# One gather of 8 KB rows for 75 of 96 lists, and product, gelu, gate and sum list by list

### What does this kernel compute?

```python
u_e = jnp.take(u, idx, axis=0)          # 128 first rows for each token
v_e = jnp.take(v, idx, axis=0)          # 128 second rows for each token
act = jax.nn.gelu(jnp.einsum('ted,td->te', u_e, xc).astype(jnp.float32))
return jnp.einsum('te,ted->td', (gate * act).astype(v_e.dtype), v_e)
```

### What was edited?

A new table `peer_uv` holds for each expert its first and second row side by side, 8 KB. Lists 0 to 20 (`EARLY`) are gathered and looked at as before, products first, sums last. Lists 21 to 95 are gathered once, from the new table. For these VectorE forms the product, ScalarE then takes the gelu of that one column and multiplies it with the gate (`gated_list`), and VectorE adds the second half of the same rows to `sums`. `peer_schedule` writes the events in their new order, `row_rooms` places single rows in any of nine rooms and pairs in rooms (0,1), (2,3), (4,5) or (6,7), the last of which lies in `raw` and is used until unit 50 of the second stage. The two unit buffers that lie where `sums` is are given up at unit 52 of the first stage instead of 127.

```diff
@@ peer_schedule
-            n = 1 if c >= LOOKS and q < LISTS and ((2 * (c - LOOKS) + j) % 5 < 4 if c < GATED - 2 or c >= SPREAD else j == 0) else 0
-            looks[c, j] = list(range(q, q + n))
-            q += n
+            looks[c, j] = []
+            if LOOKS <= c < SPREAD and n < EARLY and ((2 * (c - LOOKS) + j) % 5 < 4 if c < GATED - 2 else j == 0):
+                looks[c, j].append(len(events))
+                events.append((n, DOT))
+                n += 1
+            if c >= SPREAD and (c - SPREAD) % 8 != 7:
+                looks[c, j].append(len(events))
+                events.append((n, (DOT, SUM)[j]))
+                n += j
...
-        n = min(2 * LISTS - q, 1 if k % 11 != 10 else 0)
...
+    rest = [(m, w) for m in range(n, LISTS) for w in (DOT, SUM)] + [(LISTS + i, SUM) for i in range(EARLY)]
+        if rest and k % 7 != 6:
+            looks[k].append(len(events))
+            unit.setdefault(rest[0][0], k)
+            events.append(rest.pop(0))
@@ row_rooms (new)
+        places = [(h, h + 1) for h in (0, 2, 4, 6)] if EARLY <= n < LISTS else [(h,) for h in range(N_ROWS)]
+        if ROW_UNIT.get(n, 0) >= RAW_UNTIL:
+            places = [p for p in places if p[-1] < N_ROWS - IN_RAW]
+        place = min(places, key=lambda p: (max(until[h] for h in p), p))
@@ unit_slots
-        until[s], last[s] = 127, 1
+        until[s], last[s] = 2 * SPREAD - 1, 1
@@ ScalarE
+                def gated_list(n, q):
+                    a = Peer.act[:, n:n + 1]
+                    if n == EARLY:
+                        e.wait_ge(s_lgate, 96 * (l + 1))
+                    e.wait_ge(*looked(l, q))
+                    me.did(e.activation(a, a, ACT.Gelu_apprx_tanh))
+                    me.wait()
+                    e.activation(a, a, ACT.Copy, scale=Peer.gate[:, n:n + 1]).then_inc(s_rgelu, 1)
...
+                        for q in LOOKS_AT[c, j]:
+                            if c >= SPREAD and EVENTS[q][1] == SUM:
+                                gated_list(EVENTS[q][0], q)
...
-                    if k == ALL_LOOKED:
-                        e.wait_ge(*looked(l, LISTS))
-                        e.activation(Peer.act, Peer.act, ACT.Gelu_apprx_tanh).then_inc(s_lgelu, 1)
+                    if k == 0:
+                        e.wait_ge(*looked(l, EARLY))
+                        e.activation(Peer.act[:, 0:EARLY], Peer.act[:, 0:EARLY], ACT.Gelu_apprx_tanh).then_inc(s_lgelu, 1)
                     if k in ahead:
                         hi_to(ahead[k])
+                    for q in LOOKS_AT[k]:
+                        if EVENTS[q][1] == DOT:
+                            gated_list(EVENTS[q][0], q + 1)
@@ VectorE, look(q)
+                    if what == DOT:
+                        e.wait_ge(*rows_landed(l, n))
+                        e.tensor_tensor_reduce(rows[:, 0:UNIT], rows[:, 0:UNIT], copies, 1.0, 0.0, ALU.mult, ALU.add,
+                                               w).then_inc(s_looked, 1)
+                        return
...
+                    if n >= LISTS:
+                        e.wait_ge(*rows_landed(l, n))
+                        second = rows
+                    else:
+                        e.wait_ge(*gelued(l, n))
+                        second = rows[:, UNIT:2 * UNIT]
...
+                        e.scalar_tensor_tensor(out=sums, in0=second, scalar=w, in1=sums, op0=ALU.mult,
                                                op1=ALU.add).then_inc(s_looked, 1)
@@ GpSimd, look_up(l, n)
-                table = A[f"peer_ur{l}"] if q < LISTS else A[f"peer_v{l}"].rearrange("n p d -> (n p) d")
+                table = A[f"peer_ur{l}"] if n < EARLY else A[f"peer_uv{l}"] if n < LISTS else \
+                    A[f"peer_v{l}"].rearrange("n p d -> (n p) d")
+                if ROOM_AFTER[n] >= 0:
+                    e.wait_ge(*looked(l, ROOM_AFTER[n] + 1))
+                e.indirect_dma_start(out=rows_at(n), out_offset=None, in_=table,
                                      in_offset=bass.IndirectOffsetOnAxis(ap=Peer.idx[:, i:i + 1], axis=0)
+                                     ).then_inc(s_row[ROOMS[n][0]], 16)
@@ layouts
+        a[f"peer_uv{l}"] = np.concatenate([v["peer_u"][l], v["peer_v"][l]], 1)
```

More of the change, by code:

```diff
@@ L250, in peer_schedule @@
         tokens.append(4 * max(0, at - 2))
     assert at == GROUPS + 2, at
-    last = None
+    rest = [(m, w) for m in range(n, LISTS) for w in (DOT, SUM)] + [(LISTS + i, SUM) for i in range(EARLY)]
+    unit = {}
     for k in range(128):
-        n = min(2 * LISTS - q, 1 if k % 11 != 10 else 0)
[L255 to L260, removed]
@@ L261, in peer_schedule @@
-    return steps, looks, tokens, gathers, last, later
-SLOTS = [unit_slots(l) for l in range(2)]
-STEPS_AT, LOOKS_AT, TOKENS, GATHERS, ALL_LOOKED, LATER = peer_schedule()
-LOOK_UNIT = {q: k for k in range(128) for q in LOOKS_AT[k]}
+        looks[k] = []
+        if rest and k % 7 != 6:
+            looks[k].append(len(events))
+            unit.setdefault(rest[0][0], k)
+            events.append(rest.pop(0))
+    assert not rest and len(events) == 2 * LISTS
+    return steps, looks, tokens, events, before, unit
@@ new lines, in row_rooms @@
+def row_rooms():
+    rooms, after, until = [], [], [-1] * N_ROWS
+    for n in range(LISTS + EARLY):
+        places = [(h, h + 1) for h in (0, 2, 4, 6)] if EARLY <= n < LISTS else [(h,) for h in range(N_ROWS)]
+        if ROW_UNIT.get(n, 0) >= RAW_UNTIL:
+            places = [p for p in places if p[-1] < N_ROWS - IN_RAW]
+        place = min(places, key=lambda p: (max(until[h] for h in p), p))
+        rooms.append(place)
+        after.append(max(until[h] for h in place))
+        assert after[n] < min(i for i, (m, w) in enumerate(EVENTS) if m == n)
+        for h in place:
+            until[h] = max(i for i, (m, w) in enumerate(EVENTS) if m == n)
+    return rooms, after, max(until[N_ROWS - IN_RAW:]) + 1
@@ L267 @@
+SLOTS = [unit_slots(l) for l in range(2)]
+DOT, SUM = 0, 1
+STEPS_AT, LOOKS_AT, TOKENS, EVENTS, BEFORE, ROW_UNIT = peer_schedule()
+ROOMS, ROOM_AFTER, RAW_FREE = row_rooms()
+GATHERS = [next(n for n, after in enumerate(ROOM_AFTER) if after >= m) - (3 if i < 2 else 0) for i, m in enumerate(BEFORE)]
+IN_FIRST = min(ROW_UNIT)
+LATER = min(n for n in ROW_UNIT if ROW_UNIT[n] >= 58) + 4
 LEAD = 8
@@ L519, in build @@
             copies = several(R, 2, UNIT)
-            rows = several(R, N_ROWS - IN_RAW, UNIT) + [raw[:, i, :] for i in range(IN_RAW)]
+            rooms = R(N_ROWS - IN_RAW, UNIT)
             keys = region(big, 30080)(2, UNIT)
@@ L2551, in look @@
                 def look(q):
[L2553 to L2557, removed]
+                    n, what = EVENTS[q]
+                    i, rows = n % LISTS, rows_at(n)
+                    copies, sums, w = Peer.copies[i // PAIRS], Peer.sums[i // PAIRS], Peer.act[:, i:i + 1]
@@ L2567, in look @@
+                    if n == EARLY:
+                        e.wait_ge(*plain_used(l, 2 * SPREAD))
                     e.wait_ge(*looked(l, q))
[L2568 to L2569 removed]
+                    if n in (EARLY, PAIRS):
+                        e.tensor_scalar(sums, second, w, None, ALU.mult).then_inc(s_looked, 1)
                     else:
[L2571 removed]
+                        e.scalar_tensor_tensor(out=sums, in0=second, scalar=w, in1=sums, op0=ALU.mult,
```

59 lines of the change are left out of this document (29 added, 30 removed).

### What did one profiled run look like?

The page is one execution under the profiler, slowest core; times in us unless marked ns, Lnnn a source line. Parts: engine busy times, 40 slices in busy tenths (PEclk is TensorE's granted clock), DMA queues, the critical chain, the costliest instruction groups (busy, mean ns, idle before and its releaser), DMA issues.

```text
span 2057.3 us, 33110 instructions
## 1 busy us (share of the span) xinstructions
PE 1996.1 (97%) x13084; PEld 1835.8 (89%) x13084; DVE 1376.7 (67%) x2724; ACT 656.1 (32%) x1331; POOL 580.4 (28%) x539
## 2 busy tenths in 40 slices
PE   9999999999999998989999999999999999999999
PEld 9877899899999888977699989999988888777887
DVE  7566589877755545458849977774535637877885
ACT  3455411354400000036541144430000105765554
POOL 1000103767654333200101376754343410000000
PEclk9999999999999999999999999999999999999999
DMA  7536679999999999914468999999999974334565
GB/s 264 195 124 224 246 277 348 372 409 398 381 394 409 409 409 409 380 62 144 155 248 297 374 409 408 398 373 409 409 406 409 409 292 138 113 124 141 189 193 164
DMA packets 169273, 612.42 MB, mean 298 GB/s; under 512 B 19984, under 2 KB 20096, under 8 KB 168864
## 3 DMA queue, kind: packets, MB, share of 16 engines
q1 hardware_dynamic: 107712, 391.63, 51.3%
q0 software_dynamic: 59984, 217.28, 27.2%
q10 hardware_dynamic: 1424, 1.41, 0.2%
HBM read 606.89 MB, written 1.05 MB: 295 GB/s over the span
## 4 chain that ended last, share of the span: by engine, by line
PE 65%; DMA 17%; DVE 14%; ACT 1%; issue 1%; POOL 1%; ACTq 0%; POOLq 0%; DVEq 0%
PE ps L1060 16%; PE ps L1029 15%; DMA plain<-in_peer_v 12%; PE ps L733 5%; PE ps L769 4%; PE ps L772 4%; PE ps L776 4%; PE ps L816 4%; PE ps L736 3%; DVE big L2398 2%; DVE big L2157 2%; PE ps L805 2%; DVE big L2394 2%; PE ps L1016 2%; DMA big<-in_peer_ur,big 1%; PE ps L868 1%
## 5 line engine op out<-in xcount | busy, mean ns | idle before, releaser
L1060 PE MATMUL ps<-big,plain 128*128 128x160 f32 x2576 | 379.6, 307 | 20.0 <-DMA plain<-in_peer_v 17.6
L1060 PEld LDWEIGHTS ps<-big,plain 128*128 128x128 f32 x2576 | 361.9, 194 | 35.6 <-issue 23.3
L2571 DVE SCALAR_TENSOR_TENSOR big<-big 128x1024 f32<-128x1024 f32 x166 | 213.3, 1285 | 216.0 <-DMA big<-in_peer_v,big 214.3
L2151 DVE TENSOR_TENSOR lo<-raw,hi 128x1024 fp32r<-128x1024 f32 (+1 forms) x195 | 236.2, 1219 | 113.2 <-ACT hi L1544 112.5
L3253 POOL DMA_INDIRECT big<-in_peer_v,big x168 | 177.4, 1056 | 289.1 <-PE ps L1060 158.3
L1544 ACT ACTIVATE hi<-raw 128x1024 fp32r<-128x1024 f32 (+1 forms) x195 | 204.8, 1055 | 157.8 <-PE ps L776 53.2
L1029 PE MATMUL ps<-big,plain 128*128 128x160 f32 x1712 | 242.9, 301 | 0.0
L1029 PEld LDWEIGHTS ps<-big,plain 128*128 128x128 f32 x1712 | 234.3, 190 | 0.0
L3253 POOL DMA_INDIRECT big<-in_peer_ur,big x132 | 161.6, 1225 | 149.3 <-DVE big L2565 116.4
L1060 PE MATMUL ps<-big,plain_in_xs 128*128 128x160 f32 x1216 | 174.9, 302 | 5.9 <-DMA plain_in_xs<-in_peer_v 4.9
L2565 DVE CUSTOM_DVE_ANT_0 big<-big 128x1024 f32<-128x1024 f32 x132 | 160.5, 1230 | 26.7 <-DMA big<-in_peer_ur,big 26.6
(11 more groups left out here) (417 smaller groups left out, 2986.9 us busy)
## 6 DMA issues: line engine op xcount, KB each, us to landing
plain<-in_peer_v SPq DMA_DIRECT2D x161, 512.0 KB, 15.6
plain<-in_peer_u SPq DMA_DIRECT2D x107, 512.0 KB, 8.4
plain_in_xs<-in_peer_v SPq DMA_DIRECT2D x76, 512.0 KB, 21.0
plain_in_xs<-in_peer_u SPq DMA_DIRECT2D x68, 512.0 KB, 8.6
big<-in_peer_u SPq DMA_DIRECT2D x64, 512.0 KB, 7.7
raw<-in_ret_vg SPq DMA_DIRECT2D x32, 512.0 KB, 4.2
raw<-in_peer_q SPq DMA_DIRECT2D x24, 512.0 KB, 5.3
raw<-in_ffn_up SPq DMA_DIRECT2D x22, 512.0 KB, 3.5
```

The source lines that it names most:

```text
L1060: ins = e.matmul(us[b // 2].view[:, b % 2 * DENSE:(b % 2 + 1) * DENSE], w[:, b * 128:(b + 1) * 128], experts[:, k, :], start=k == 0 and b ...
L2151: e.tensor_tensor(ul[:, 0:w], raw[:, i % N_RAW, 0:w], uh[:, 0:w].bitcast(F32), ALU.subtract).then_inc(s_lo, 1)
L2571: e.scalar_tensor_tensor(out=sums, in0=rows, scalar=w, in1=sums, op0=ALU.mult, op1=ALU.add).then_inc(s_looked, 1)
```

### How long did it take before?

| what | us |
|---|---|
| three runs | 2063.12, 2063.3, 2070.76 (median 2063.3) |
| profiled execution | 2059.14 |
| its span, first to last instruction | 2057.3 |
| TensorE busy | 1996.1 (97%) |
| VectorE busy | 1376.7 (67%) |
| ScalarE busy | 656.1 (32%) |
| GpSimd busy | 580.4 (28%) |
| DMA | 612.42 MB, 298 GB/s over the span |

### What was expected?

The DMA was taken to bound the second-weight stage, TensorE the first. Idle DMA -8.2, packets -3 and handover +2 made -9.2 us: 2059.1 to 2049.9, plus 4.2 to the median, 2054.1; range 2036 to 2076.

### Faster or slower?

New time over old: 0.9946, so faster.

The changed kernel takes 2053.44 us at the median (2052.78 to 2053.97), the kernel before 2064.24 on the same chip: a ratio of 0.9946, 95% interval 0.9935 to 0.9958. That is 11 us faster, and 0.7 us from the forecast of 2054.1.

The account below looks back on a forecast made before the run.

Parts of the forecast that it names:

- What bounds the kernel: Both layers: the second-weight stage runs at the DMA's pace, the first-weight stage at TensorE's own.
- The idle DMA, -8.2: First-weight stages: half-lists used earlier fill 12.6 us of idle DMA, 4.4 stay idle, 8.2 us gained.
- one to three fewer: Paired rooms: one to three fewer half-lists read ahead, so of seven used earlier 4 to 6 remain gained.
- rival A: Rooms after unit 50: idle DMA only moves, sums slip; gain shrinks to 0 to 4, 2058 to 2063; chance 0.14.
- Packets, -3: Gathers of both layers: 8 KB rows save 19,200 packets, 3 us gained.
- what would show it: Sign for the packets: more than 409 GB/s in full windows.
- Half of the middle of a row that straddles zero: Packet price: 5 ns a packet makes 5.8 us, ends 13 lost and 25 gained; half taken, 3 us.
- rival C: Packets are worth the upper end, 25 us instead of 3: 2032; chance 0.07.
- Handover, +2: First stage: ScalarE's gelu and gate per list cost 1 us of TensorE's time a layer, 2 us lost.
- the step of 0.60 us: Between product and sum: two ScalarE operations of 0.20 us and the passing on, some 0.6 us a list.
- Rival B: First stage: ScalarE and VectorE become the chain, stretching it 20 us or more: 2074 to 2094; chance 0.22.
- GpSimd, 0: GpSimd issues 150 gathers fewer of 384 and only gets freer; cost 0.

Follow-up runs that it names:

- after: The changed kernel itself, as measured and profiled: 2053.44 us, ratio 0.9946 to the kernel before.
- after_dense: The changed kernel with its 103 left half-lists in ten of eleven second-stage units instead of six of seven: 2061.20 us.
- earlier_spread: The kernel before with 89 half-lists beside the first weights, one-hot rows three gathers sooner, the 103 left in six of seven units: 2058.76 us.
- before_earlier: The kernel before with 89 half-lists beside the first weights (17 of 19 units instead of 4 of 5), nothing else changed: 2068.49 us.
- earlier_builds_first: The kernel before with 89 half-lists beside the first weights and GpSimd building each one-hot row three gathers sooner: 2067.67 us.
- two_builds_first: The changed kernel with two 4 KB gathers for each of lists 21 to 95 and one-hot rows built one list's gathers sooner: 2062.94 us.
- no_handover: The changed kernel without gelu and gate between product and sum for lists 21 to 95: 2052.54 us.
- with tables: The kernel before with the two new tables of 8 KB rows in memory, unread: 2063.22 us.
- spaced_more: The changed kernel with each layer's first nine gathers held apart, waiting for half-units 24 to 35 of the first weights: 2044.01 us.
- pool_work: The changed kernel with a GpSimd fill of 128x1024 behind each of 29 gathers (lists 26 to 54) in each layer: 2053.06 us.
- two_gathers: The changed kernel with lists 21 to 95 brought by two gathers of 4 KB rows each, order and rooms kept: 2071.22 us.

### Why was the prediction right, and which steps were not?

**What bounds the kernel: right.** The second stage runs at the DMA's pace for most of its length, and more bandwidth there is time won. What I left out is its end: TensorE runs without a wait for the last 43 us in layer 0 of after (836.67 to 879.84), and `after_dense` and `earlier_spread` show that this decides what moving a transfer is worth.

**The idle DMA, -8.2: this step failed.** I priced seven half-lists used earlier at their DMA time, and took no notice of where in the second stage they were missing afterwards. Three things are mixed in it, and the runs separate them:

- Used earlier and nothing else (`before_earlier`): +4.5. With one-hot rows sooner (`earlier_builds_first`): +5.4.
- Spread over six of seven units as well (`earlier_spread`): -5.8. The spreading, which the prediction did not price, is worth 11 us there and 8 in after. With it the term comes near its size, 5.8 of 8.2.
- Forming product and sum list by list in pairs of rooms, with two 4 KB gathers (`two_builds_first`): +0.6, so 6.4 us lost again. Of these the handover is little, by `no_handover` (0.2 us, within 4). For the rest the windows of layer 0 show a reason; my own allowance of "one to three fewer" half-lists read ahead was right in size, but I set it against too large a gap (from 480 to 580 us 2.8 MB are missing to 409 GB/s in the earlier trace rows, 1.9 MB with tables):

The windows 340:380 and 540:580 of the kernel with tables,

```profile
340.00:360.00 20.00, 20.00 (x150) 20.00 (x149) 19.66 (x61) 1.75 (x4) 2.68 (x3) 1.00 0.91 334
360.00:380.00 20.00, 20.00 (x150) 20.00 (x150) 19.69 (x41) 5.37 (x9) 12.98 (x11) 1.00 0.88 311
...
540.00:560.00 20.00, 20.00 (x170) 19.85 (x169) 16.66 (x32) 8.88 (x30) 14.93 (x13) 1.00 1.01 395
560.00:580.00 20.00, 20.00 (x154) 19.96 (x153) 15.67 (x27) 1.26 (x6) 7.52 (x7) 1.00 0.94 336
```

and of two_builds_first:

```profile
340.00:360.00 20.00, 20.00 (x149) 20.00 (x148) 19.66 (x65) 1.75 (x4) 2.81 (x3) 1.00 0.92 328
360.00:380.00 20.00, 20.00 (x151) 20.00 (x150) 19.72 (x40) 5.37 (x9) 11.69 (x9) 1.00 0.71 251
...
540.00:560.00 20.00, 20.00 (x170) 19.81 (x170) 18.17 (x32) 11.82 (x41) 14.52 (x13) 1.00 1.01 400
560.00:580.00 20.00, 20.00 (x158) 19.92 (x157) 14.37 (x20) 4.43 (x20) 13.36 (x13) 1.00 1.03 409
```

From 540 to 580 it reads 78 GB/s more over 20 us, 1.6 MB; from 340 to 380 it reads 66 less, 1.3 MB. Four fifths of that idle DMA has only moved ahead by 200 us; 1.3 MB are 3.2 us at 409. The other kernels that go list by list lack these bytes in layer 0 too: 285 to 297 GB/s from 340 to 380 us, where the kernels of the old order read 318 to 343. Only `spaced_more`, which holds its gathers into that window, reads 341. That is rival A in its essence, though at another place than I put it: not late sums after unit 50, but fewer rows fetched ahead before pair 26. In layer 1 I found no such loss ahead of the stage, so for that layer's share of the 6.4 us the cause stays open.

The whole change without its long rows (`two_builds_first`) is thus worth +0.6, within 2, where the prediction's terms for it were -8.2 and +2.

**Packets, -3: the sign and what would show it were right, the size was too small.** The rise of the ceiling from 409 to 414 GB/s was named as what would show it. It holds while the pairs are gathered, some 400 us of a layer (380 to 780 us in layer 0), and makes 400 x (1 - 409/414) = 4.8 us there, 9.7 for both; the runs give 11.7, within 3 (`two_builds_first` to after). Half of the middle of a row that straddles zero was not a price but a guess; the measurement lies between the 3 us and the 25 of rival C. The rule of the Trainium skill ("DMA: Bandwidth & Descriptors", "Why small descriptors are slow"), some 3 cycles for a packet, gave an estimate of 4.4 us; it has the sign, and the measurement is twice to three times that.

**Handover, +2: the step of 0.60 us was right, the total is too small to tell.** By `no_handover` it costs 0.2 us in all, uncertain by some 4, so neither 0 nor 2 is excluded. In the first stage it may cost more than the 1 us a layer that was taken (2.8 and 1.7 us there), and the second stage gives it back. Rival B did not come at its price, 20 to 40 us: from 380 to 480 us TensorE idles 3.6 us, put down to no engine, where before had 4.5 and the kernel with tables none:

```profile
380.00:480.00 100.00, 100.00 (x826) 99.07 (x825) 72.68 (x152) 47.76 (x145) 74.19 (x59) 1.00 1.03 409
```

**GpSimd, 0: right for this change, for an incomplete reason.** It only gets freer, and `pool_work` shows 57 us of its time in the first stages to be free. But `two_gathers` shows that this holds only as long as its one-hot rows don't stand behind a gather that waits: 75 more gathers a layer in that order cost 6.4 us more than in the better one.

Added up as us of 2063: earlier use +4.5, one-hot rows +0.9, spreading -11.2, list by list +6.4, 8 KB rows -11.7, together -11.1. Each step is uncertain by some 3 us and is what it is in this order of the runs. The forecast had -8.2, +2 and -3. That both come to about the same was chance.

### What carries over to other kernels?

A transfer moved out of a stage that waits for the DMA pays only if the transfers left are spread so that the DMA is the limit to the stage's end; price the move at the difference of the two engines' paces where the transfer is missing, not at its own length. When half-size rooms are paired, look for the idle DMA at the other end of the schedule before counting it as filled. And read a change of row size from the GB/s of the full windows: one per cent more is 8 us where a kernel has 800 us of them.

### What did the runs show of the hardware?

While gathers of 128 rows of 8 KB run beside 512 KB loads, the 16 DMA engines move 414 GB/s from 580 to 780 us in all six kernels that have them; with rows of 4 KB they move 407 to 409 there, in eight kernels. In one and the same execution the rate falls from 414 to 409 GB/s where the gathers change from 8 KB rows to 4 KB. Nine gathers of 4 KB rows issued within 10 us went with TensorE and VectorE standing together for some 3 us, in 10 of 11 traces; spread over 24 and 27 us they did not, in one trace and both of its layers. A GpSimd fill of 128x1024 took 0.98 us, and 58 of them between gathers of the first stages cost nothing.
